# Out projections of a two-layer decoder step: additions issued one tile ahead, four PSUM bank pairs in turn, one weight split moved

## The chip, the cores and the metric

One NeuronCore of one Trainium2 chip runs the whole kernel. The metric is device time in microseconds (us) of that core, the median of several executions; lower is better. One execution was also recorded by the hardware profiler, and the rows below come from it. Engines: PE (TensorE), DVE (VectorE), ACT (ScalarE), POOL (GpSimd), SP (SyncE, here the queue of weight loads).

## What is computed

512 prompt tokens and 8 sample tokens (T = 520 columns) go through two layers of width 1024. What matters here is the end of each mixer and the start of the FFN behind it:

```python
hp = rmsnorm(yp, mix_norm[i])
...
yp = yp + jnp.concatenate([op, mem_attention(mqp, mkv_p)], axis=-1) @ w_out
...
yp = yp + 0.5 * swiglu(rmsnorm(yp, ffn_norm[i, 1]), w_ffn_in[i, 1], w_ffn_out[i, 1])
```

The mixer of layer 0 has 1024 outputs (so `w_out` is 1024 x 1024), that of layer 1 has 512 (512 x 1024). Every layer has an FFN ahead of the mixer and one behind it, so four in all, ffn(0) to ffn(3).

## The kernel before, in words

Activations lie with features on partitions: `y` is the residual, eight tiles (KT = 8) of 128 features by 520 tokens. Every product is done in three passes of split operands: a value is divided into a head (`xh`, `wh`, `acth`, rounded to the matmul's format) and a rest (`xl`, `wl`, `actl`), and `product` (line 551) sums head x head, head x rest and rest x head over `nk` tiles of the inner dimension, in two column halves of 260, so a tile of output is 6 x nk matmuls and takes two PSUM banks, a bank pair.

**Weights** come in chunks of 128 x 2048 values, numbered through the program. SP loads chunk n into `raw[n % 2]`, ACT makes the head (`split`, line 1051, semaphore `w_head`), DVE the rest (`split`, line 1342, semaphore `w_rest`), PE waits for both with `chunk_ready` and reports the chunk's last tile with `w_used`. A chunk's head may be formed when the chunk two before it has been used. In the out projection a chunk holds two output tiles in layer 0 (nk = 8) and four in layer 1 (nk = 4), so layer 0 has four such chunks and layer 1 two, `out_chunk` and `out_chunk + 1`.

**The out projection** is `tiles_out`, which each engine has in its own form, in an order written out by hand:

- PE (line 998): for each of eight output tiles m it waits for the chunk at a chunk's first tile, and, from m = 2 on, until `y_added` shows that tile m - 2 has been added, since tile m is written into that tile's bank pair (banks 0-1 and 4-5 in turn).
- DVE (line 1893): for each tile the addition of PSUM to `y` (`add_out`, line 1374), then the rest `xl` of the next norm's input (`prepare`, line 1355), which waits for ACT's `xh` of that tile; after a chunk's last tile the rest of the chunk two ahead.
- ACT (line 1301): for each tile the square into `tu` (line 1073) and the head `xh` (line 1077), both after the addition; then the weight head in the same places. The square of tile m waits until POOL has summed that of tile m - 2.
- POOL (line 1954): the running sum `ssum` of the squares.

Behind it comes the FFN. PE's first product there takes bank pair 0-1, so it waits until seven of the eight tiles have been added, and it waits for `xh` and `xl` of tile kt ahead of its kt-th group of six matmuls. After that product stand the four matmuls of `rms` (line 576), which need `ssum` of all eight tiles. The instructions of each engine run in the order written: an instruction that waits holds up all that stand behind it on that engine.

In layer 1 the second chunk of `w_out` (`out_chunk + 1`) is split ahead of `tiles_out`: its head on ACT by `weight_head(1, 1)` after `outputs_head`, its rest on DVE after `outputs_rest`. In this document the norm's input parts of tile m are called the head and the rest of tile m.

Of the kernel before, what the change touches and what calls it, by code (L numbers as in the profile page):

```python
# [26 lines left out]
ALU = mybir.AluOpType  # L27
# [5 lines left out]
KT = D // P  # L33
# [85 lines left out]
def build(nc, ins, outs):  # L119
    plan, n_chunks = chunk_plan()  # L120
    with ExitStack() as ctx:
# [22 lines left out]
        wh = placed("wh", [P, 2, CH], F32R, W_AT)  # L144
        wl = placed("wl", [P, 2, CH], F32R, W_AT + 2 * CH)
# [92 lines left out]
        def halves(x):  # L238
            return x.rearrange("p (h t) -> p h t", h=2)

        def bank2(b):
            return ps[:, b:b + 2, 0:TH]
# [48 lines left out]
        def place(all_pairs):  # L291

            group = 0
            for u, q in enumerate(all_pairs):
# [14 lines left out]
                for what in ("s", "p"):  # L309
# [14 lines left out]
                 acc=56, out_kt=4, ot0=8, out0=4, mem_q=12)]  # L324
# [46 lines left out]
        def out_tiles_per_chunk(M):  # L371
            return CH // (M["out_kt"] * P)

        def out_done(M, m):
            per = out_tiles_per_chunk(M)
            if m % per == per - 1:
                return w_used, M["out_chunk"] + m // per + 1
            return out_first, (0 if M["layer"] == 0 else 4) + m - m // per + 1
# [167 lines left out]
        def _(pe):  # L546
# [4 lines left out]
            def product(out, heads, rests, xheads, xrests, nk, before=None):  # L551

                for kt in range(nk):
                    if before is not None:
                        before(kt)
                    for i, (w, x) in enumerate(((heads, xheads), (heads, xrests), (rests, xheads))):
                        for o, moving in zip(out, x(kt)):
                            mm = pe.matmul(o, w(kt), moving, start=(kt == 0 and i == 0),  # L558
                                           stop=(kt == nk - 1 and i == 2))
                return mm  # L560
# [4 lines left out]
            def tile_of(buf, slot, t, width=2):  # L565

                return lambda kt: buf[:, slot, (kt * width + t) * P:(kt * width + t + 1) * P]

            def two_banks(b):
                return [ps[:, b + h, 0:TH] for h in range(2)]  # L570
# [427 lines left out]
            def tiles_out(M):  # L998
                per, acc, nk = out_tiles_per_chunk(M), M["acc"], M["out_kt"]

                def o_split(kt):
                    pe.wait_ge(ot_head, M["ot0"] + kt + 1)
                    pe.wait_ge(ot_rest, M["ot0"] + kt + 1)

                pe.wait_ge(rows_stored, M["layer"] + 1)
                for m in range(KT):
                    n = M["out_chunk"] + m // per
                    if m % per == 0:
                        chunk_ready(n)
                    if m >= 2:  # L1010
                        pe.wait_ge(y_added, acc + m - 1)
                    done, _ = out_done(M, m)
                    product(two_banks(4 * (m % 2)), tile_of(wh, n % 2, m % per, per), tile_of(wl, n % 2, m % per, per),
                            by_halves(acth), by_halves(actl), nk, o_split if m == 0 else None)\
                        .then_inc(done, 1)

# [27 lines left out]
        def _(act):  # L1044
# [19 lines left out]
            def prepare(norm, m, acc=None, i=None, last=False):  # L1064

                at = m if i is None else 2 * i + m
                more = 0 if i is None else 2 * i
                if acc is not None:
                    act.wait_ge(y_added, more + (acc + m + 1))
                if norm > 0 or m >= 2:  # L1070
                    act.wait_ge(ssum_done, more + (KT * norm + m - 1))
                tile = y[:, m, :] if i is None else y[:, bass.ds(at, 1), :].rearrange("p a t -> p (a t)")
                act.activation(tu[:, m % 2, :], tile, ACT.Square).then_inc(sq_ready, 1)  # L1073
                if not last:
                    gain = gains[:, norm, m:m + 1] if i is None else gains[:, norm, bass.ds(at, 1)]
                    to = xh[:, m, :] if i is None else xh[:, bass.ds(at, 1), :].rearrange("p a t -> p (a t)")
                    act.activation(to, tile, ACT.Identity, scale=gain).then_inc(x_head, 1)  # L1077
# [198 lines left out]
            def weight_head(layer, c):  # L1276
                n = mixers[layer]["out_chunk"] + c
                act.wait_ge(r_used, last_in_place(layer, n) + 1)
                split(n)
# [21 lines left out]
            def tiles_out(M):  # L1301
                for m in range(KT):
                    prepare(M["norm"] + 1, m, M["acc"])
                    if (m + 1) % out_tiles_per_chunk(M) == 0:
                        split(M["out_chunk"] + m // out_tiles_per_chunk(M) + 2)

# [20 lines left out]
            act.dma_start(outs["v_b"], b_v[:, :, :, :]).then_inc(out_written, 16)  # L1327
            attend(pairs[1][8:])
            outputs_head(B)
            weight_head(1, 1)  # L1330
            tiles_out(B)
            ffn(3)
            root(6, 0)
# [3 lines left out]
        def _(dve):  # L1337
# [7 lines left out]
            def prepare(norm, m, i=None):  # L1345

                more = 0 if i is None else 2 * i
                dve.wait_ge(x_head, more + (KT * norm + m + 1))
                if i is None:
                    tile, gain, head, rest = y[:, m, :], gains[:, norm, m:m + 1], xh[:, m, :], xl[:, m, :]  # L1350
                else:
                    at = bass.ds(2 * i + m, 1)
                    tile, head, rest = (v[:, at, :].rearrange("p a t -> p (a t)") for v in (y, xh, xl))
                    gain = gains[:, norm, at]
                dve.scalar_tensor_tensor(rest, tile, gain, head.bitcast(F32), ALU.mult, ALU.subtract)\  # L1355
                   .then_inc(x_rest, 1)
# [7 lines left out]
                        d = dve.reciprocal(rtok[0:r, cols], rtok[0:r, cols])  # L1364
                    d.then_inc(rtok_ready, 1)

            def add_out(scale, m, acc, done, count, i=None):

                more = 0 if i is None else 2 * i
                dve.wait_ge(done, more + count)  # L1370
                if acc + m > 0:
                    dve.wait_ge(y_added, more + (acc + m))
                tile = y[:, m, :] if i is None else y[:, bass.ds(2 * i + m, 1), :].rearrange("p a t -> p (a t)")
                dve.scalar_tensor_tensor(halves(tile), bank2(4 * (m % 2)), scale, halves(tile), ALU.mult, ALU.add)\  # L1374
                   .then_inc(y_added, 1)

            def memory_keys_values():
# [514 lines left out]

            def tiles_out(M):
                nk = M["out_kt"]
                for m in range(KT):
                    done, count = out_done(M, m)
                    add_out(1.0, m, M["acc"], done, count)
                    if m == 0:

                        dve.wait_ge(ot_rest, M["ot0"] + nk)  # L1900
                    prepare(M["norm"] + 1, m)
                    if (m + 1) % out_tiles_per_chunk(M) == 0:
                        split(M["out_chunk"] + m // out_tiles_per_chunk(M) + 2)

# [22 lines left out]
            attend(pairs[1][8:], None, weight_rest)  # L1927
            rows_store_b()
            outputs_rest(B)
            split(B["out_chunk"] + 1)  # L1930
            tiles_out(B)
            ffn(3)
            invert(6)
# [233 lines left out]
```

## Time and profile before

| what | value |
|---|---|
| median of 3 executions | 2201.82 us (2201.4 to 2203.38) |
| the profiled execution, first to last instruction (its span) | 2200.4 us |
| PE busy | 2099.2 us, 95% |
| DVE busy | 1002.2 us, 46% |
| ACT busy | 709.5 us, 32% |
| POOL busy | 337.4 us, 15% |
| layer 0: out projection and first FFN product | about 736 to 790 us of the span |
| layer 1: out projection and first FFN product | about 1773 to 1808 us of the span |

The profile prints no time of the profiled execution beside its span; the span is 1.4 us under the median, so the profiled execution is taken as an ordinary one. The tile names in the rows are the program's buffers; `ps` is PSUM. A row of the timeline gives start, duration, engine, line, what is written from what, and in brackets how long the engine had been idle and what ended that.

### The profile page before, as it was taken

To read this page: it belongs to the slowest core of one execution; us is meant where nothing else is said; L and a number is where in the kernel's file an instruction comes from. 1 tells how busy PE (TensorE), PEld (TensorE's weight loads), DVE (VectorE), ACT (ScalarE), POOL (GpSimd) and SP (SyncE) were. 2 spreads that over 40 slices of the span, in tenths; PEclk is the share of its full clock that TensorE was granted. 3 is DMA by queue.
4 is the path that set the end of the run, shared out by engine and by line. 5 is a ranking of instruction groups with operands and counts; after the bars stand their busy time and mean duration, and the time that the engine had idled before them with its cause. 6 is when DMAs were issued, how large, how long until landed. Compare 5 with 4: busy or idle time off the path is not lost.

```text
span 2200.4 us, 43138 instructions
## 1 busy us (share of the span) xinstructions
PE 2099.2 (95%) x17509; PEld 2000.3 (91%) x17509; DVE 1002.2 (46%) x1415; ACT 709.5 (32%) x917; POOL 337.4 (15%) x301
## 2 busy tenths in 40 slices
PE   6999999989878899999999999999998989999997
PEld 6999999977745799999999999999997679999997
DVE  7333333565895543333354333335532363333344
ACT  5332223431245433322233322223223543322232
POOL 2010011132232110100111100011421121100111
PEclk9999999999979999999999999999999999999998
DMA  5324422321553232333234233325336122223212
GB/s 212 134 79 141 167 96 96 120 64 45 178 181 90 90 127 95 119 113 118 81 134 158 91 109 124 115 68 188 103 103 226 44 78 86 82 86 110 94 62 75
DMA packets 60068, 246.58 MB, mean 112 GB/s; under 512 B 8642, under 2 KB 30538, under 8 KB 42930
## 3 DMA queue, kind: packets, MB, share of 16 engines
q1 hardware_dynamic: 58082, 212.31, 28.8%
q10 hardware_dynamic: 1872, 32.67, 4.1%
q8 instruction: 80, 1.31, 0.3%
q14 instruction: 34, 0.28, 0.0%
HBM read 234.67 MB, written 34.80 MB: 122 GB/s over the span
## 4 chain that ended last, share of the span: by engine, by line
PE 86%; DVE 7%; issue 2%; ACT 2%; SPq 1%; DMA 0%; POOL 0%; ACTq 0%; DVEq 0%; POOLq 0%
PE ps L558 80%; PE ps L770 1%; PE ps L789 1%; PE ps L749 1%; DVE tk L1800 1%; DVE wl L1342 1%; DVE tkw L1803 1%; ACT wh L1051 1%; DVE xl L1355 1%; PE ps L757 1%; DVE a_sc L1872 1%; SPq L399 0%; PE ps L949 0%; DVE pbuf L1568 0%; PE ps L989 0%
## 5 line engine op out<-in xcount | busy, mean ns | idle before, releaser
L558 PE MATMUL ps<-xh,wh 128*128 128x260 f32 x3296 | 667.1, 284 | 5.8 <-DVE memv L1395 3.6
L558 PE MATMUL ps<-xh,wl 128*128 128x260 f32 x3296 | 665.6, 284 | 0.0
L558 PE MATMUL ps<-xl,wh 128*128 128x260 f32 x3296 | 664.6, 283 | 0.0
L1342 DVE TENSOR_TENSOR wl<-raw,wh 128x2048 fp32r<-128x2048 f32 x181 | 421.0, 2326 | 322.9 <-ACT wh L1051 322.9
L558 PEld LDWEIGHTS ps<-xh,wh 128*128 128x128 f32 x3296 | 510.3, 189 | 6.8 <-DVE memv L1395 3.8
L558 PEld LDWEIGHTS ps<-xh,wl 128*128 128x128 f32 x3296 | 509.6, 189 | 0.0
L558 PEld LDWEIGHTS ps<-xl,wh 128*128 128x128 f32 x3296 | 508.4, 189 | 0.0
L1051 ACT ACTIVATE wh<-raw 128x2048 fp32r<-128x2048 f32 x181 | 344.9, 1906 | 347.4 <-PE ps L558 296.5
L558 PE MATMUL ps<-acth,wh 128*128 128x260 f32 x1600 | 323.3, 283 | 10.2 <-DVE actl L1890 7.6
L558 PE MATMUL ps<-actl,wh 128*128 128x260 f32 x1600 | 323.5, 284 | 0.0
L558 PE MATMUL ps<-acth,wl 128*128 128x260 f32 x1600 | 322.5, 283 | 0.0
L1964 POOL TENSOR_TENSOR actl<-tg,acth 128x520 f32 x88 | 116.2, 1320 | 1193.0 <-ACT acth L1128 1193.0
L1126 ACT ACTIVATE tg<-tg 128x520 f32<-128x520 f32 x88 | 56.3, 640 | 638.1 <-DVE tg L1435 638.1
L558 PEld LDWEIGHTS ps<-acth,wh 128*128 128x128 f32 x1600 | 247.7, 189 | 11.7 <-issue 9.4
L558 PEld LDWEIGHTS ps<-acth,wl 128*128 128x128 f32 x1600 | 247.6, 189 | 0.0
L558 PEld LDWEIGHTS ps<-actl,wh 128*128 128x128 f32 x1600 | 247.5, 189 | 0.0
L1435 DVE TENSOR_TENSOR tg<-ps,rstd 128x520 f32<-128x520 f32 x88 | 61.6, 700 | 397.7 <-PE ps L558 397.7
L1374 DVE SCALAR_TENSOR_TENSOR y<-ps,y 128x520 f32 (+1 forms) x80 | 55.9, 698 | 182.8 <-PE ps L558 182.8
L1954 POOL TENSOR_TENSOR ssum<-ssum,tu 128x520 f32<-128x520 f32 x49 | 67.5, 1378 | 218.4 <-ACT tu L1073 217.5
L1073 ACT ACTIVATE tu<-y 128x520 f32<-128x520 f32 (+1 forms) x56 | 35.7, 638 | 186.6 <-DVE y L1374 183.6
L1994 POOL TENSOR_SCALAR tg<-ident,stats 128x128 f32<-128x128 f32 x96 | 58.9, 625 | 229.6 <-DVE stats L1576 229.6
L1355 DVE SCALAR_TENSOR_TENSOR xl<-y,gains,xh 128x520 fp32r<-128x520 f32 (+1 forms) x48 | 59.1, 1242 | 59.8 <-ACT xh L1077 59.8
(264 smaller groups left out, 1604.4 us busy)
## 6 DMA issues: line engine op xcount, KB each, us to landing
raw<-in_w_ffn_in SPq DMA_DIRECT2D x88, 1024.0 KB, 4.8
raw<-in_w_ffn_out SPq DMA_DIRECT2D x32, 768.0 KB, 4.3
raw<-in_w_ffn_out SPq DMA_DIRECT2D x32, 640.0 KB, 3.9
raw<-in_w_in_b SPq DMA_DIRECT2D x10, 1024.0 KB, 5.0
raw<-in_w_in_a SPq DMA_DIRECT2D x9, 1024.0 KB, 4.9
out_state<-in_state ACTq DMA_DIRECT2D x8, 1022.0 KB, 5.9
ring_w<-in_kpool SPq DMA_DIRECT2D x48, 128.0 KB, 2.3
raw<-in_w_mem SPq DMA_DIRECT2D x4, 1024.0 KB, 7.0
```

The lines of the kernel that those rows point to most:

```text
L558: mm = pe.matmul(o, w(kt), moving, start=(kt == 0 and i == 0), stop=(kt == nk - 1 and i == 2))
L749: mm = pe.matmul(psf[:, at:at + w], b_tiles[2 * g + q["tile"]][rows, every], b_tiles[6 + 2 * g + q["tile"]][rows, keys], start=True, stop= ...
L1051: act.activation(wh[:, n % 2, :], raw[:, n % 2, :], ACT.Copy).then_inc(w_head, 1)
L1073: act.activation(tu[:, m % 2, :], tile, ACT.Square).then_inc(sq_ready, 1)
L1126: act.activation(tg[:, b, :], tg[:, b, :], ACT.Silu).then_inc(silu_ready, 1)
L1342: dve.tensor_tensor(wl[:, n % 2, :], raw[:, n % 2, :], wh[:, n % 2, :].bitcast(F32), ALU.subtract)\
L1355: dve.scalar_tensor_tensor(rest, tile, gain, head.bitcast(F32), ALU.mult, ALU.subtract)\
L1374: dve.scalar_tensor_tensor(halves(tile), bank2(4 * (m % 2)), scale, halves(tile), ALU.mult, ALU.add)\
L1435: dve.tensor_tensor(halves(tg[:, b, :]), bank2(4 * b), halves(rstd[:, :]), ALU.mult)\
L1954: pool.tensor_tensor(ssum[:, :], ssum[:, :], tu[:, m % 2, :], ALU.add).then_inc(ssum_done, 1)
L1964: pool.tensor_tensor(actl[:, at, :].rearrange("p a t -> p (a t)"), tg[:, b, :], acth[:, at, :].rearrange("p a t -> p (a t)").bitcast(F32), ...
L1994: d = pool.tensor_scalar(diag[:, u % 2, h, :], ident[:, :], stats[:, 3, col:col + 1], None, ALU.mult)
```

## The change

Three things are edited, all around `tiles_out`:

1. PE writes tile m into bank pair 2*(m % 4), so four pairs (all eight banks) are used in turn, and it waits, from m = 4 on, for the addition of tile m - 4. DVE reads each tile from the same pair.
2. On DVE the addition of tile m + 1 is issued ahead of the rest of tile m.
3. In layer 1 the split of the second chunk of `w_out` is moved, on ACT and on DVE, from ahead of `tiles_out` to just after tile 0's head and rest.

```diff
@@ PE, tiles_out
-                    if m >= 2:
-                        pe.wait_ge(y_added, acc + m - 1)
+                    if m >= 4:
+                        pe.wait_ge(y_added, acc + m - 3)
                     done, _ = out_done(M, m)
-                    product(two_banks(4 * (m % 2)), tile_of(wh, n % 2, m % per, per), tile_of(wl, n % 2, m % per, per),
+                    product(two_banks(2 * (m % 4)), tile_of(wh, n % 2, m % per, per), tile_of(wl, n % 2, m % per, per),
@@ ACT, tiles_out
                     prepare(M["norm"] + 1, m, M["acc"])
+                    if m == 0 and M["layer"] == 1:
+                        weight_head(1, 1)
@@ ACT, program
             outputs_head(B)
-            weight_head(1, 1)
             tiles_out(B)
@@ DVE, add_out
-                dve.scalar_tensor_tensor(halves(tile), bank2(4 * (m % 2)), scale, halves(tile), ALU.mult, ALU.add)\
+                dve.scalar_tensor_tensor(halves(tile), bank2(4 * (m % 2) if bank is None else bank), scale, halves(tile), ALU.mult, ALU.add)\
@@ DVE, tiles_out
+                def add(m):
+                    done, count = out_done(M, m)
+                    add_out(1.0, m, M["acc"], done, count, bank=2 * (m % 4))
+                add(0)
+                dve.wait_ge(ot_rest, M["ot0"] + nk)
                 for m in range(KT):
-                    done, count = out_done(M, m)
-                    add_out(1.0, m, M["acc"], done, count)
-                    if m == 0:
-                        dve.wait_ge(ot_rest, M["ot0"] + nk)
+                    if m + 1 < KT:
+                        add(m + 1)
                     prepare(M["norm"] + 1, m)
+                    if m == 0 and M["layer"] == 1:
+                        split(M["out_chunk"] + 1)
                     if (m + 1) % out_tiles_per_chunk(M) == 0:
                         split(M["out_chunk"] + m // out_tiles_per_chunk(M) + 2)
@@ DVE, program
             outputs_rest(B)
-            split(B["out_chunk"] + 1)
             tiles_out(B)
```

Layer 1's `tiles_out` on DVE before, from the last rest of the attention's output (`actl`) to the fifth addition (`y<-ps,y`), with `wl` a weight chunk's rest and `xl` a tile's rest:

```order
L1890 TENSOR_TENSOR actl<-ot,acth 128x520 x4
L1342 TENSOR_TENSOR wl<-raw,wh 128x2048
L1374 SCALAR_TENSOR_TENSOR y<-ps,y 128x520
L1355 SCALAR_TENSOR_TENSOR xl<-y,gains,xh 128x520
L1374 SCALAR_TENSOR_TENSOR y<-ps,y 128x520
L1355 SCALAR_TENSOR_TENSOR xl<-y,gains,xh 128x520
L1374 SCALAR_TENSOR_TENSOR y<-ps,y 128x520
L1355 SCALAR_TENSOR_TENSOR xl<-y,gains,xh 128x520
L1374 SCALAR_TENSOR_TENSOR y<-ps,y 128x520
L1355 SCALAR_TENSOR_TENSOR xl<-y,gains,xh 128x520
L1342 TENSOR_TENSOR wl<-raw,wh 128x2048
L1374 SCALAR_TENSOR_TENSOR y<-ps,y 128x520
```

The same place with the change (its lines are one higher):

```order
L1891 TENSOR_TENSOR actl<-ot,acth 128x520 x4
L1375 SCALAR_TENSOR_TENSOR y<-ps,y 128x520 x2
L1356 SCALAR_TENSOR_TENSOR xl<-y,gains,xh 128x520
L1343 TENSOR_TENSOR wl<-raw,wh 128x2048
L1375 SCALAR_TENSOR_TENSOR y<-ps,y 128x520
L1356 SCALAR_TENSOR_TENSOR xl<-y,gains,xh 128x520
L1375 SCALAR_TENSOR_TENSOR y<-ps,y 128x520
L1356 SCALAR_TENSOR_TENSOR xl<-y,gains,xh 128x520
L1375 SCALAR_TENSOR_TENSOR y<-ps,y 128x520
L1356 SCALAR_TENSOR_TENSOR xl<-y,gains,xh 128x520
L1343 TENSOR_TENSOR wl<-raw,wh 128x2048
```

The first weight rest moved behind the additions of tiles 0 and 1 and tile 0's rest; every further addition stands one tile earlier than the rest that it stood behind, and the first FFN chunk's rest now stands behind the addition of tile 4.

On ACT in layer 1, the only difference (`wh` is a weight chunk's head, `tu` and `xh` the square and the head of a tile):

```order
 L1274 ACTIVATE acth<-ot 128x520 x4
-L1051 ACTIVATE wh<-raw 128x2048
-L1073 ACTIVATE tu<-y 128x520
-L1077 ACTIVATE xh<-y,gains 128x520
+L1073 ACTIVATE tu<-y 128x520
+L1077 ACTIVATE xh<-y,gains 128x520
+L1051 ACTIVATE wh<-raw 128x2048
 L1073 ACTIVATE tu<-y 128x520
 L1077 ACTIVATE xh<-y,gains 128x520
```

The second chunk's head moved behind the square and head of tile 0. PE's matmuls stand in the same order as before.

## Rows read from the trace of the kernel before

**Rows 1.** The page: span, busy time by engine, chain by engine (us, share of span).
```profile
span 2200.4 us, 43138 instructions
...
PE 2099.2 (95%) x17509; PEld 2000.3 (91%) x17509; DVE 1002.2 (46%) x1415; ACT 709.5 (32%) x917; POOL 337.4 (15%) x301
...
PE 86%; DVE 7%; issue 2%; ACT 2%; SPq 1%; DMA 0%; POOL 0%; ACTq 0%; DVEq 0%; POOLq 0%
```

**Rows 2.** Windows: busy us of each engine (instructions), granted clock, DMA share.
```profile
739.06:790.19 51.13, 51.13 (x426) 51.01 (x425) 27.57 (x23) 20.05 (x22) 9.79 (x8) 1.00 0.24 83
1773.19:1777.80 4.61, 4.61 (x26) 4.61 (x26) 3.75 (x4) 2.51 (x3) 0.00 (x0) 0.63 0.01 2
1776.71:1808.25 31.54, 28.86 (x231) 27.94 (x231) 19.79 (x19) 14.96 (x19) 9.79 (x8) 1.00 0.19 68
1808.25:2125.20 316.95, 316.95 (x2643) 316.95 (x2642) 118.42 (x102) 88.56 (x78) 27.72 (x21) 1.00 0.26 89
```

**Rows 3.** Timeline of PE, layer 1's out projection: start, us, what, [idle before <-releaser].
```profile
1777.68 0.40 PE L558 MATMUL ps<-acth,wh 128*128 128x260 f32 x2
...
1794.08 0.51 PE L558 MATMUL ps<-acth,wh 128*128 128x260 f32 x2 [1.90 <-DVE y L1374]
...
1797.30 0.52 PE L558 MATMUL ps<-acth,wh 128*128 128x260 f32 x2
...
1800.53 0.52 PE L558 MATMUL ps<-xh,wh 128*128 128x260 f32 x2
...
1806.46 0.48 PE L558 MATMUL ps<-xh,wh 128*128 128x260 f32 x2 [0.63 <-DVE xl L1355]
...
1807.25 1.04 PE L576 MATMUL ps<-ssum,ones 128*128 128x260 f32 x4
```

**Rows 4.** Chain that ended last, one tile of layer 1: start us, us, what.
```profile
1796.56 0.69 DVE y L1374
...
1797.31 0.52 issue
1797.83 0.72 ACT xh L1077
...
1798.61 1.18 issue
```

**Rows 5.** Timeline of DVE, layer 0's out projection: tiles 3 and 7.
```profile
760.61 0.70 DVE L1374 SCALAR_TENSOR_TENSOR y<-ps,y 128x520 f32<-128x520 f32 x1 [2.16 <-PE ps L558]
...
783.62 0.70 DVE L1374 SCALAR_TENSOR_TENSOR y<-ps,y 128x520 f32<-128x520 f32 x1 [2.17 <-PE ps L558]
```

**Rows 6.** Timeline of DVE, layer 1: second chunk's split; the rest of tile 5.
```profile
1775.73 2.29 DVE L1342 TENSOR_TENSOR wl<-raw,wh 128x2048 fp32r<-128x2048 f32 x1 [0.86 <-ACT wh L1051]
...
1798.57 1.29 DVE L1355 SCALAR_TENSOR_TENSOR xl<-y,gains,xh 128x520 fp32r<-128x520 f32 x1 [1.33 <-ACT xh L1077]
```

**Rows 7.** Timeline of ACT, layer 1: the head of one weight chunk.
```profile
1789.19 1.90 ACT L1051 ACTIVATE wh<-raw 128x2048 fp32r<-128x2048 f32 x1
```

**Rows 8.** Timeline of DVE at the start of the program.
```profile
37.53 2.60 DVE L1342 TENSOR_TENSOR wl<-raw,wh 128x2048 fp32r<-128x2048 f32 x1
40.06 5.91 DVE L1355 SCALAR_TENSOR_TENSOR xl<-y,gains,xh 128x520 fp32r<-128x520 f32 x4
```

**Rows 9.** Timeline of POOL at the start of the program, one sum alone.
```profile
38.13 3.17 POOL L1954 TENSOR_TENSOR ssum<-ssum,tu 128x520 f32<-128x520 f32 x1
```

**Rows 10.** Timeline of POOL, layer 1: one sum of squares.
```profile
1798.00 1.31 POOL L1954 TENSOR_TENSOR ssum<-ssum,tu 128x520 f32<-128x520 f32 x1 [1.92 <-ACT tu L1073]
```

**Rows 11.** All executions of four lines: ns min/median/max, first and last start.
```profile
L1342 DVE TENSOR_TENSOR wl<-raw,wh x181: 2269/2293/3396, 7.6 to 2172.0; 128x2048 fp32r<-128x2048 f32 x181
L1355 DVE SCALAR_TENSOR_TENSOR xl<-y,gains,xh x48: 747/1232/1804, 30.5 to 1805.0; 128x520 fp32r<-128x520 f32 x24, - x24
L1374 DVE SCALAR_TENSOR_TENSOR y<-ps,y x80: 684/700/701, 199.3 to 2183.2; 128x520 f32 x54, 128x520 f32<-128x520 f32 x26
L1954 POOL TENSOR_TENSOR ssum<-ssum,tu x49: 1277/1311/3167, 31.2 to 2184.7; 128x520 f32<-128x520 f32 x49
```

More of the change, by code:

```diff
@@ L1365, in invert, with add_out @@
                     d.then_inc(rtok_ready, 1)
-            def add_out(scale, m, acc, done, count, i=None):
+            def add_out(scale, m, acc, done, count, i=None, bank=None):
                 more = 0 if i is None else 2 * i
```

## The prediction

> **What bounds the kernel now.** I read the page first. PE is busy 2099.2 of 2200.4 us and has 86% of the chain that ended last [rows 1]: a change in another engine's order is worth what it takes out of PE's idle time, and no more. So the second view is windows of PE's time. In layer 0 the stretch from a warm PE in tile 0 to the first matmul behind the FFN's rms has no idle time, 51.13 us busy of 51.13; in layer 1 the same stretch lasts 31.54 us with 28.86 busy; the FFN behind it is full again, 316.95 of 316.95 [rows 2]. The reader is to see that only one of the two out projections can give anything.
>
> The third view, PE's timeline in layer 1, shows where: tile 1 begins at 1777.68; tile 6 waited 1.90 us for an addition; tiles 6 and 7 and the FFN's first product then begin 3.22 and 3.23 us apart, though 24 matmuls need less; and the last six matmuls of that product waited 0.63 us for the last tile's rest [rows 3]. The fourth view, the chain, shows the 3.23 us: the addition 0.69, then the square on ACT (0.52 until the head starts), the head 0.72, and 1.18 us of the rest before the next addition [rows 4]. DVE issues an addition only behind the previous tile's rest, which waits for ACT: one trip round DVE and ACT per tile, 3.23 us, against PE's 2.88. The stretch between tiles 3 and 4 holds a weight split besides, and this is what emptied PE's two-tile lead.
>
> **The sum.** PE's pace first: 316.95 us for 2643 matmuls is 0.120 us each [rows 2], so 2.88 us for a tile of layer 1 (24 matmuls) and 5.76 for one of layer 0 or an FFN product of this kind (48). The layer 0 window holds 7 x 48 + 34 + 48 = 418 product matmuls and 4 of rms without a gap. The layer 1 window holds 7 x 24 + 8 + 48 = 224 and the same 4. Without a gap it would last 51.13 - 194 x 0.120 = 27.9 us. It lasts 31.54 [rows 2]: **3.7 us** are all there is to have. The timeline agrees: seven tiles from 1777.68 would put the FFN's product at 1797.8 instead of 1800.53 (2.7 us), and from 1800.53 its 48 matmuls would end at 1806.3 while rms began at 1807.25 (1.0 us) [rows 3].
>
> Does the changed order reach it? I lay out layer 1 anew, PE without gaps: tile m from 1777.68 + 2.88(m - 1), an addition possible some 0.2 us after the tile's end. Durations: addition 0.70 (never over 0.701 in 80), rest 0.75 alone and up to 1.80 beside POOL's sum, split 2.29 at the median [rows 11], ACT 0.52 and 0.72 for square and head [rows 4], a weight head 1.90 [rows 7].
>
> - Tile 0: addition 1777.9 to 1778.6. ACT has its square and head by 1779.9 and then forms the moved weight head to 1781.8. DVE is held by the addition of tile 1, possible from 1780.8, to 1781.5, then tile 0's rest to 1782.2, then the moved split to 1784.5. Tile 4, the first to need that chunk, begins at 1786.3: 1.8 us spare. Before, this split ran from 1775.73 while PE was in tile 0 [rows 6]; there it cost nothing, and here it costs nothing either.
> - Tiles 2 to 4: additions at 1784.5, 1786.6 and 1789.5, each followed by the rest of the tile before. The first FFN chunk's split follows tile 3's rest, 1790.9 to 1793.2; it is needed at 1797.8.
> - Tiles 5 to 7: the addition of tile 5 comes 1 us late, at 1793.2, that of tile 6 at 1795.2, on time, and that of tile 7 at 1798.1. ACT delivers tile 7's head at 1800.1; its rest, beside POOL's sum, is done by 1801.4. PE needs it for its last six matmuls at 1797.8 + 42 x 0.120 = 1802.8: 1.4 us spare. POOL's sum is done by 1800.9, and rms needs it at 1803.6.
> - The bank pairs: with four of them, tile m waits for the addition of tile m - 4, at least 5 us old in this layout. PE's wait costs nothing.
>
> So all 3.7 us go, and behind rms PE is full until 2125 [rows 2], whose work is the same and only begins earlier. The weight load that follows the moved split is released 6.5 us later than before but is not needed for another 15; its cover is that lead.
>
> **Layer 0** I cost at zero. There the addition of tile m + 1 waits for a tile of 5.76 us, and rests and three of the four remaining splits now stand behind it: the split for tile 4 was free to start after tile 1 was added, and now waits for tile 2. PE paces the additions at (783.62 - 760.61) / 4 = 5.75 us [rows 5]. Behind an addition at the start of PE's tile m, the rest (0.65 of engine time) and the split (2.29) end 3.8 us into it, and the chunk is needed 5.76 us in: 1.9 us spare, three times. ACT's order is unchanged there. What is late next is nothing, as long as those 1.9 us last.
>
> Profiled span: 2200.4 - 3.7 = 2196.7. The median of the runs stands 1.4 us above the span, so **2198.1 us**, 0.17% less. A measurement of this kernel can tell about 0.2%, 4.4 us, from no change; the whole gain lies under that.
>
> **A cost between bounds.** DVE and POOL get in each other's way. The rest of tile 5 took from 1798.57 to 1799.86, 1.29 us, where POOL's sum ended at 1799.31 [rows 6, 10]: it moved only once POOL was done. It goes the other way too: at the start of the program a split of 2.60 us began at 37.53 and the sum that POOL began at 38.13 took 3.17 us instead of 1.31; four rests in a row there took 5.91 us [rows 8, 9, 11]. With the change the splits come close behind additions, when POOL sums. At the least it costs DVE nothing more than now. At the most every rest takes 1.80 and both splits 3.40 (the maxima of rows 11): 8 x 0.70 + 8 x 1.80 + 2 x 3.40 = 26.8 us of DVE from 1777.9, so the last rest at 1804.7 instead of 1802.8, and 1.9 of the 3.7 us are lost. I take nothing lost, since the rows of this very stretch (1.29 for a rest, 2.29 for both splits) are the nearer ones and leave 1.4 us spare.
>
> The Trainium skill (SBUF — State Buffer, section "Who interferes with whom") has a rule that speaks against this change: a VectorE instruction with two SBUF inputs and a GpSimd instruction that reads SBUF exclude each other for the whole instruction, whichever comes first. Additions, which read PSUM and one SBUF tile, would be free of it, rests and splits not. The trace agrees with both halves (0.701 at most for additions, 1.80 for rests) [rows 11].
>
> **Rivals.**
> - **A, the blocked pair eats part of the gain.** A split on DVE holds up POOL's sum, ACT's square of two tiles later waits for that sum, and the last head comes late. For: rows 8 and 9. Against: in my layout the sums behind the two splits would end at 1785.7 and 1794.3, and ACT wants them at 1787.3 and 1795.8. It gives, by the bounds above, 1.8 to 3.5 us: 2198.3 to 2200.0. 16%.
> - **B, layer 0 pays.** The split for tile 4, for tile 6 and for the FFN's first product ends after PE wants it. Price: three times what it is late. If tile 1's rest takes 1.80, the split 2.60, and a sum of 1.31 goes in between, it ends 0.22 + 0.70 + 1.80 + 1.31 + 2.60 = 6.6 us into the tile, 0.9 late: 2.6 us in all, gain 1.1. The change turns slower than before from 1.23 us late each (3.7 / 3), and slower by over 0.2% from 2.7 us (8.1 / 3): 2206.2 or more. Against: PE's 5.76 us tile leaves both POOL and DVE half idle in layer 0 (27.57 and 9.79 of 51.13 us busy) [rows 2]. 4%, of it 3% slower by over 0.2%.
> - **C, more than PE's gaps.** PE starts layer 1's tiles partly at its lower level of 1.2 GHz: over the first 4.61 us the granted clock was 0.63, and 26 matmuls took what 38 do at the full 2.4 GHz [rows 2], 1.5 us lost. Where in its work the clock rises may differ between executions. If it falls out well in the runs, 2196.6; badly, 2199.6. The good side is 10%.
> - **D, nothing moves:** another wait ends the chain, for example the second FFN product's chunk, whose split comes after tile 7's rest: to about 1804.1, needed at 1810.3. 3%, at 2201.8.
>
> **How the numbers follow.** The forecast has 67%; some 8 of those points lie over 0.2% by scatter alone (0.7 us from 3.7 to 4.4; the three runs span 2.0 us). With C that makes 0.19 faster, and I give 0.22 for gains I have not seen; slower by over 0.2% 0.03; the remainder, 0.75, is within 0.2%. The range reaches down to C, rounded to 2196.5, and up to the worst of A, 2200.0 plus 0.2 for the scatter: 2200.2. It leaves out B and D and the tails.
>
> **What would show it.** In the profile of the changed kernel: the layer 1 window at 27.9 us and PE busy all of it; the FFN's rms near 1803.6; the moved split on DVE ending about 1784.5 and tile 4 on time; the last rest ending before 1802.8; no gap of PE in layer 0, whose splits end 1.9 us ahead of tiles 4 and 6. It is wrong if PE shows a wait for `w_rest` at tile 4 of either layer, if rests of 1.80 us are the rule and the last of them ends PE's wait, or if the stretch behind rms changes in length.

## The result, and the profile after

| | before | changed |
|---|---|---|
| median of 10 executions each | 2200.93 us (2198.54 to 2203.92) | 2196.34 us (2193.42 to 2197.75) |
| ratio, 95% interval | | 0.9975 (0.9967 to 0.9983) |
| profiled execution, span | 2200.4 us | 2191.4 us |

The change is faster, by 4.6 us between the medians and by 5.5 us after the ratio. Forecast were 3.7. The page of the changed kernel (span; busy us by engine; the chain by engine):

```profile
span 2191.4 us, 43136 instructions
...
PE 2094.7 (96%) x17509; PEld 1997.7 (91%) x17509; DVE 995.3 (45%) x1415; ACT 709.4 (32%) x917; POOL 347.8 (16%) x301
...
PE 88%; DVE 7%; issue 2%; ACT 1%; SPq 1%; DMA 0%; POOL 0%; ACTq 0%; DVEq 0%; POOLq 0%
```

Nine microseconds between two spans are more than the change is worth, so the first thing to do is to cut both profiles at the same places of the program. A few marks do: the square roots behind each rms on ACT, the first score matmul of layer 1's attention and the first matmul of its out projection on PE.

| stage (us) | before | changed |
|---|---|---|
| start, to the first square root | 58.0 | 56.1 |
| first FFN | 384.4 | 384.4 |
| layer 0: mixer, to its out projection | 293.5 | 293.6 |
| layer 0: out projection, first FFN product, rms | 54.35 | 54.22 |
| two FFNs | 765.9 | 765.9 |
| layer 1: projections into the mixer | 119.1 | 119.1 |
| layer 1: attention | 97.9 | 94.9 |
| layer 1: out projection, first FFN product, rms | **35.14** | **31.19** |
| last FFN and the final norm | 392.1 | 392.0 |

3.95 us are gone from the stage that the change edits. Another 3.0 are gone from layer 1's attention and 1.9 from the start of the program, where nothing was changed, and the first experiments ask whether that is scatter. The windows of the changed kernel (busy us of PE, weight load, DVE, ACT, POOL, then granted clock, DMA share, GB/s), answering to [rows 2]:

```profile
737.15:788.42 51.27, 51.27 (x427) 51.15 (x426) 23.85 (x23) 20.25 (x23) 15.70 (x8) 1.00 0.25 83
1768.24:1799.36 31.12, 31.12 (x246) 31.00 (x246) 21.01 (x22) 17.37 (x22) 14.25 (x8) 0.95 0.21 69
1771.35:1799.36 28.01, 28.01 (x234) 27.89 (x232) 19.32 (x19) 16.67 (x20) 14.25 (x8) 1.00 0.23 76
1799.36:2116.10 316.74, 316.74 (x2641) 316.74 (x2640) 117.59 (x101) 88.55 (x78) 27.71 (x21) 1.00 0.27 89
```

The first, third and fourth are the stretches of [rows 2] again: layer 0 full, 51.27 for 51.13; layer 1 now full too, 28.01 of 28.01 where it was 28.86 of 31.54 (it begins two matmuls earlier here, where the clock has risen); and the FFN behind it of nearly the same length, 316.74 for 316.95. From its very first matmul (second row) the stage has no idle time of PE: the 1.90 and 0.63 us of [rows 3] have no row any more. DVE in that stage:

```profile
1772.74 0.70 DVE L1375 SCALAR_TENSOR_TENSOR y<-ps,y 128x520 f32<-128x520 f32 x1 [2.81 <-PE ps L558]
1776.04 0.70 DVE L1375 SCALAR_TENSOR_TENSOR y<-ps,y 128x520 f32<-128x520 f32 x1 [2.60 <-PE ps L558]
1776.66 0.75 DVE L1356 SCALAR_TENSOR_TENSOR xl<-y,gains,xh 128x520 fp32r<-128x520 f32 x1
1777.33 2.29 DVE L1343 TENSOR_TENSOR wl<-raw,wh 128x2048 fp32r<-128x2048 f32 x1
1779.53 0.69 DVE L1375 SCALAR_TENSOR_TENSOR y<-ps,y 128x520 f32<-128x520 f32 x1
1780.14 1.20 DVE L1356 SCALAR_TENSOR_TENSOR xl<-y,gains,xh 128x520 fp32r<-128x520 f32 x1
1781.36 0.70 DVE L1375 SCALAR_TENSOR_TENSOR y<-ps,y 128x520 f32<-128x520 f32 x1
...
1784.22 0.70 DVE L1375 SCALAR_TENSOR_TENSOR y<-ps,y 128x520 f32<-128x520 f32 x1 [1.15 <-PE ps L558]
...
1785.51 2.29 DVE L1343 TENSOR_TENSOR wl<-raw,wh 128x2048 fp32r<-128x2048 f32 x1
1787.71 0.69 DVE L1375 SCALAR_TENSOR_TENSOR y<-ps,y 128x520 f32<-128x520 f32 x1
...
1792.82 0.70 DVE L1375 SCALAR_TENSOR_TENSOR y<-ps,y 128x520 f32<-128x520 f32 x1 [1.50 <-PE ps L558]
...
1794.85 1.29 DVE L1356 SCALAR_TENSOR_TENSOR xl<-y,gains,xh 128x520 fp32r<-128x520 f32 x1 [0.66 <-ACT xh L1077]
```

Against [rows 4]: the addition at 1776.04 waits for PE ("2.60 <-PE") and for nothing of ACT's. The moved weight rest runs 1777.33 to 1779.62, where it stood at 1775.73 before the first addition [rows 6]. The last addition waits for PE (1.50), and the last rest is done at 1796.14. From 1771.35, late in tile 0, the whole stage took 28.01 us; 27.9 had been worked out, for two matmuls fewer.

```profile
1774.18 0.62 POOL L1958 COPY ssum<-tu 128x520 f32<-128x520 f32 x1 [13.10 <-ACT tu L1073]
1777.50 3.28 POOL L1961 TENSOR_TENSOR ssum<-ssum,tu 128x520 f32<-128x520 f32 x1 [2.70 <-ACT tu L1073]
...
1785.76 3.20 POOL L1961 TENSOR_TENSOR ssum<-ssum,tu 128x520 f32<-128x520 f32 x1 [1.51 <-ACT tu L1073]
...
1794.27 1.31 POOL L1961 TENSOR_TENSOR ssum<-ssum,tu 128x520 f32<-128x520 f32 x1 [1.56 <-ACT tu L1073]
```

A sum of squares that starts just behind a split takes 3.28 and 3.20 us instead of 1.31 [rows 10]: the splits at 1777.33 and 1785.51 held it up. The sums behind and between them took 1.31 to 1.54. PE waited for none of them. One row of ACT's reads as if it had: the square of tile 6, at 1790.69, is put down to POOL ("1.00 <-POOL ssum"). But it needs only the sum of tile 4, which had ended at 1788.96, while the addition of tile 6 ended at 1790.65: it waited for the addition.

Layer 0, around tiles 2 and 3:

```profile
752.95 0.70 DVE L1375 SCALAR_TENSOR_TENSOR y<-ps,y 128x520 f32<-128x520 f32 x1 [4.32 <-PE ps L558]
753.57 0.75 DVE L1356 SCALAR_TENSOR_TENSOR xl<-y,gains,xh 128x520 fp32r<-128x520 f32 x1
754.24 2.28 DVE L1343 TENSOR_TENSOR wl<-raw,wh 128x2048 fp32r<-128x2048 f32 x1
758.70 0.70 DVE L1375 SCALAR_TENSOR_TENSOR y<-ps,y 128x520 f32<-128x520 f32 x1 [2.18 <-PE ps L558]
```

The split ends at 756.52 and DVE idles until tile 3's last matmul, where tile 4 begins (758.50): 2.0 us spare, where 1.9 had been worked out. The rest at 753.57 took 0.75 us. In this stage seven of the eight rests now take that, where before seven took 1.28 to 1.30: the new order runs them while POOL has no sum.

### The profile page after: what moved, and what is told of

Same layout as the page of the kernel before. It is cut to its first block, busy times and chain, and to the rows that moved or that the text cites. A ratio compares the mean times of both kernels' runs of the same rounds, so it can differ in the third digit from the quotient of the medians.

```text
span 2191.4 us, 43136 instructions
## 1 busy us (share of the span) xinstructions
PE 2094.7 (96%) x17509; PEld 1997.7 (91%) x17509; DVE 995.3 (45%) x1415; ACT 709.4 (32%) x917; POOL 347.8 (16%) x301
## 3 DMA queue, kind: packets, MB, share of 16 engines
q8 instruction: 80, 1.31, 0.3%
## 4 chain that ended last, share of the span: by engine, by line
PE 88%; DVE 7%; issue 2%; ACT 1%; SPq 1%; DMA 0%; POOL 0%; ACTq 0%; DVEq 0%; POOLq 0%
PE ps L558 81%; PE ps L770 1%; PE ps L789 1%; DVE wl L1343 1%; PE ps L749 1%; DVE tk L1801 1%; DVE tkw L1804 1%; PE ps L757 1%; DVE xl L1356 1%; DVE a_sc L1873 1%; PE ps L949 0%; SPq L399 0%; DVE pbuf L1569 0%; PE ps L989 0%; ACT wh L1051 0%
## 5 line engine op out<-in xcount | busy, mean ns | idle before, releaser
L1961 POOL TENSOR_TENSOR ssum<-ssum,tu 128x520 f32<-128x520 f32 x49 | 77.9, 1591 | 203.2 <-ACT tu L1073 202.3
L1128 ACT ACTIVATE acth<-tg 128x520 f32 x88 | 56.2, 639 | 77.1 <-DVE tg L1442 77.1
```

The costliest lines, as they stand in the source:

```text
L1128: act.activation(acth[:, bass.ds(2 * i + b, 1), :].rearrange("p a t -> p (a t)"), tg[:, b, :], ACT.Copy).then_inc(act_head, 1)
L1961: pool.tensor_tensor(ssum[:, :], ssum[:, :], tu[:, m % 2, :], ALU.add).then_inc(ssum_done, 1)
```

## The experiments

Twelve runs, each timed against the kernel before on its own chip. Stages are read from each one's profile; "stretch" is the bold row above.

**Do the two extra pieces belong to the change?** First both kernels unchanged once more, each as a run of its own; the changed one later a third time.

> The unchanged kernel as a run of its own, to see what the comparison makes of no change and how far two profiles of one kernel differ stage by stage. Theory T1 (the change gains 3.7 us in layer 1's out projection and first FFN product, and nothing else; what lies beyond 3.7 in the first comparison and in the first pair of profiles is scatter between executions): ratio within 0.9990 to 1.0010; the stretch from PE's first out-projection matmul of layer 1 to the square root behind rms again 35.1 us within 0.3; the start of the program and layer 1's attention differ from the first profile by up to 3 us. Theory T2 (the change also shortens layer 1's attention, through the place of the moved instructions): attention of layer 1 again 97.9 us within 0.5, the start may differ.

> The changed kernel as a run of its own. T1: 3.7 to 4.0 us faster than before (ratio about 0.9983), out projection stretch of layer 1 again 31.2 us within 0.3, attention of layer 1 anywhere from 94 to 99 us. T2: 5 to 7 us faster (0.9975 or less), attention of layer 1 again 94.9 us within 0.5.

> The changed kernel once more, beside the three above on their chip. T1: ratio to before 0.9983 within 0.0009; layer 1's stretch 31.2 us within 0.3.

Measured: the kernel before against itself 1.0004 (0.9995 to 1.0012); the changed one 0.9983 (0.9974 to 0.9992) and 0.9986 (0.9976 to 0.9995). Stretch: 35.14 for the kernel before, 31.38 and 31.36 for the changed one. Attention of layer 1: 97.9 for the kernel before, but 97.75 and 99.15 for the changed one, so T2 falls. The start of the program took from 55.2 to 59.3 us over all profiles, with no order in it. Four windows of layer 1's attention, which no kernel here edits, show what scatters: of the kernel before, of the changed one, of the one with layer 0 alone changed (e4) and of the one with the split not moved (e7):

```profile
1675.31:1773.19 97.88, 83.78 (x945) 56.48 (x945) 36.99 (x138) 50.73 (x125) 20.89 (x32) 0.95 0.39 139
```
```profile
1673.39:1768.24 94.85, 81.24 (x944) 55.03 (x945) 36.96 (x138) 50.69 (x125) 20.89 (x32) 0.98 0.40 143
```
```profile
1675.02:1776.53 101.51, 86.42 (x944) 58.36 (x945) 37.13 (x138) 50.62 (x125) 20.82 (x32) 0.92 0.39 134
```
```profile
1678.92:1773.15 94.23, 80.53 (x944) 55.12 (x945) 36.98 (x138) 50.69 (x125) 20.90 (x32) 1.00 0.40 144
```

101.51, 97.88, 94.85 and 94.23 us go with a granted clock of 0.92, 0.95, 0.98 and 1.00, while DVE, ACT and POOL are busy for nearly the same time in all four and PE for 86.42 down to 80.53 us. Over the other profiles the order is looser (97.64 us at 0.93 in e6, 97.49 at 0.98 in e9), so the clock goes with most of these 7 us and is not shown to be all of them. The first comparison's 5.5 us are taken as 3.7 and scatter of this kind; two further comparisons give 3.7 and 3.1.

**Which layer?**

> All three edits in layer 1 alone, layer 0 as before. T1: all of the gain, the same time as the whole change (3.7 to 4.0 us, ratio 0.9983 within 0.0005), layer 1's stretch 31.2 us. T2: the same too, 5 to 7 us. If layer 0 had its own part (third theory, T3), less: 2 to 3 us.

> Four bank pairs and the additions one tile ahead in layer 0 alone; layer 1 and its split as before. T1: no difference, ratio 1.0000 within 0.0005, PE without a gap in layer 0, its rests and splits later but in time. T3: 1 to 2 us faster. The forecast's rival B would show as slower by 1 us or more with PE waiting at tiles 4 and 6 of layer 0.

The edit in both is a condition on the layer, in PE's and DVE's `tiles_out`:

```diff
-                    if m + 1 < KT:
+                    if ahead and m + 1 < KT:
                         add(m + 1)
+                    elif not ahead and m > 0:
+                        add(m)
```

Layer 1 alone: 0.998 (0.997 to 0.999), stretch 31.38. Layer 0 alone: 0.9999 (0.999 to 1.0008), stretch 35.15, and its own stage 54.7 against 54.4, within what that stage shows over all profiles without repeats (54.2 to 55.7). T1 holds, T3 falls: all of the gain is in layer 1, and layer 0 pays nothing.

**Which of the three edits?**

> Four bank pairs alone (tiles in pair m % 4, PE waits for the addition of tile m - 4); additions and the split of the second chunk where they were. T1 (DVE's order, one trip of 3.23 us round DVE and ACT per tile, is what bound layer 1, and not the bank pairs): no gain, ratio 1.0000 within 0.0008; the eighth addition of layer 1 at the same distance from the first as before (24.97 us), PE's waits for additions gone but all of them given back in the FFN's first product, whose last six matmuls wait for the last rest; stretch again 35.1 us. T4 (the bank pairs were the bound): most of 3.7 us gained, stretch 31 to 32 us.

> Additions one tile ahead alone, with two bank pairs and the split of the second chunk ahead of the tiles as before. T1: the whole gain, 3.7 us (ratio 0.9983 within 0.0008), stretch of layer 1 31.2 to 31.5 us, since tile m's addition needs only to be done before tile m + 2 begins, which it is by 2 us. T4: little gain, stretch over 34 us, PE waiting for additions at tiles 2 to 7.

> The change without the move of the second chunk's split (it stays ahead of layer 1's tiles). T1: the same as the whole change, ratio 0.9983 within 0.0008, stretch 31.2 us within 0.3; the split runs beside PE's tile 0. If the move matters (T5: moving it out of the way of the first addition is part of the gain), 0.5 us or more less gain.

> Only the split of layer 1's second chunk moved behind tile 0's head and rest, additions in their old order. T1: it now stands in the DVE-ACT trip of 3.23 us per tile, so the second addition comes 3.2 us later and all behind it with it: 3.2 us slower than before (ratio 1.0015 within 0.0008), stretch 38.3 us within 0.4. T5: equal or faster than before.

Each edit on its own, against the kernel before:

```diff
# e5: four bank pairs alone
-                    if m >= 2:
-                        pe.wait_ge(y_added, acc + m - 1)
+                    if m >= 4:
+                        pe.wait_ge(y_added, acc + m - 3)
...
# e6: additions ahead alone, on two bank pairs
+                    if m + 1 < KT:
+                        add(m + 1)
                     prepare(M["norm"] + 1, m)
...
# e8: the split's move alone (DVE; ACT likewise)
                     prepare(M["norm"] + 1, m)
+                    if m == 0 and M["layer"] == 1:
+                        split(M["out_chunk"] + 1)
```

| kernel | ratio (95%) | stretch |
|---|---|---|
| four bank pairs alone (e5) | 1.0009 (1.0000 to 1.0018) | 35.75 |
| additions ahead alone, two pairs (e6) | 0.9989 (0.9980 to 0.9999) | 31.36 |
| the change, split not moved (e7) | 0.9981 (0.9972 to 0.9990) | 31.21 |
| split moved alone (e8) | 1.0018 (1.0009 to 1.0027) | 38.20 |

The stretch settles it: additions ahead give the whole of it, 3.8 us, with two bank pairs as well as with four, and with the split in either place. (By its ratio e6 gains 2.4 us, 1.4 short of the stretch's gain; the ratio's interval, 0.2 to 4.4 us, takes in 3.8. Its profile has no idle time of PE in the stage, below, so the difference is put down to the scatter of the other stages, which was not shown for that run in particular.) T4 and T5 fall.

```profile
1771.83:1803.11 31.28, 31.28 (x245) 31.16 (x246) 20.40 (x22) 17.36 (x22) 11.91 (x8) 0.95 0.20 68
```

The split's move alone costs 3.06 us, as T1 has it. DVE's timeline there:

```profile
1776.53 0.70 DVE L1375 SCALAR_TENSOR_TENSOR y<-ps,y 128x520 f32<-128x520 f32 x1 [2.99 <-PE ps L558]
1778.63 0.76 DVE L1356 SCALAR_TENSOR_TENSOR xl<-y,gains,xh 128x520 fp32r<-128x520 f32 x1 [1.41 <-ACT xh L1077]
1780.36 2.29 DVE L1343 TENSOR_TENSOR wl<-raw,wh 128x2048 fp32r<-128x2048 f32 x1 [0.97 <-ACT wh L1051]
1782.57 0.69 DVE L1375 SCALAR_TENSOR_TENSOR y<-ps,y 128x520 f32<-128x520 f32 x1
```

The split sits between tile 0's rest and the second addition (1782.57), in the one trip round DVE and ACT that paces the stage; with additions ahead the same move is free. The three edits are not independent: the move is only harmless beside the second edit.

The bank pairs alone are the surprise: not merely no gain, but 0.6 us lost in the profiled stretch (the ratio's interval, 1.0000 to 1.0018, reaches down to no change). PE and its granted clock in that kernel:

```profile
1802.75 0.54 PE L558 MATMUL ps<-xh,wh 128*128 128x260 f32 x2 [2.58 <-DVE y L1374]
...
1810.13 1.04 PE L576 MATMUL ps<-ssum,ones 128*128 128x260 f32 x4
```

```profile
1800.00:1802.75 2.75, 0.17 (x2) 0.00 (x1) 1.87 (x2) 0.81 (x3) 1.28 (x1) 1.00 0.01 3
1802.75:1806.00 3.25, 3.25 (x16) 3.25 (x17) 1.89 (x2) 1.29 (x3) 1.30 (x1) 0.55 0.00 0
```

With four pairs PE runs through all eight tiles and then waits 2.58 us in one piece for the seventh addition. The FFN's product then starts at a granted clock of 0.55, 16 matmuls in 3.25 us, and becomes a bound of its own: the stretch is 0.6 us longer although the last addition stands where it stood, 24.91 us behind the first against 24.97. Before, the same waiting was in pieces of at most 1.90 us [rows 3] and the clock stayed at 1.00 from 1776.71 on [rows 2].

It would be easy to read this as "one long wait lowers the clock, several short ones do not". The profile of e4, whose layer 1 is that of the kernel before, speaks against it. The same wait for an addition at tile 6, and the 4 us behind it:

```profile
1797.43 0.51 PE L558 MATMUL ps<-acth,wh 128*128 128x260 f32 x2 [1.89 <-DVE y L1375]
```
```profile
1797.43:1801.43 4.00, 4.00 (x20) 4.00 (x21) 1.89 (x2) 2.04 (x4) 1.39 (x2) 0.57 0.76 262
```

Here a wait of 1.89 us was followed by a granted clock of 0.57, and the stretch was 35.15 us all the same. In e8 one of 2.89 us at tile 6 was followed by 0.57 too, and its stretch was as forecast. What the lower level costs is decided by the place: tile 6's addition comes some 2.6 us after the tile's last matmul (an estimate from the rows before: the tile starts at 1794.08 and lasts 2.88, an addition is possible 0.2 later, and this one ran at 1799.79), so slow matmuls there hold up nothing. The FFN's product in e5 had less to spare, 0.7 to 1.0 us: at full speed it would have ended at 1808.5, and its last six matmuls need a rest that ended at 1808.52; the rms began 0.9 us behind that rest in the kernel before. Slow matmuls there show. That the lower level in e5 made its 0.6 us is argued from these rows; whether four bank pairs bring it on in every execution is not shown.

**How much spare time is there?** The rests of some tiles are computed again and again ahead of themselves.

> The change with idle work put on DVE to measure its spare time: in layer 0 the rests of tiles 1, 3 and 5 are computed twice more ahead of themselves, in layer 1 that of tile 6 four times more (each about 0.8 us with its wait). T1: layer 0 has 1.96 us spare ahead of each of three splits, so 1.6 us cost nothing there and its stage stays within 0.3 us of the changed kernel's; in layer 1 the last rest may be 2.9 us later before PE waits, so 3.2 us cost 0.3 us (stretch 31.5 to 31.8). If DVE is the bound somewhere after all (T6), each repeated rest shows in full: layer 0's stage 1.6 to 4.8 us longer, layer 1's 3.2.

> The same with four repeats in layer 0 and eight in layer 1. T1: layer 0's splits come 3.2 us later, 1.2 us too late, three times, so its stage is 3 to 5 us longer, with PE waiting at tiles 4 and 6 and at the FFN's first product; layer 1's stretch is 3.6 us longer (34.8 to 35.2), all of it in front of the last twelve matmuls of the FFN's first product; in time 6.5 to 9 us slower than the change, so 3 to 5 us slower than before. T6: 9.6 us in layer 0 and 6.4 in layer 1.

```diff
+                    times = (2 if m in (1, 3, 5) else 0) if M["layer"] == 0 else (4 if m == 6 else 0)
+                    for _ in range(times):
...
+                        chain(dve.scalar_tensor_tensor(xl[:, m, :], y[:, m, :], gains[:, M["norm"] + 1, m:m + 1],
+                                                       xh[:, m, :].bitcast(F32), ALU.mult, ALU.subtract))
+                        settle()
                     prepare(M["norm"] + 1, m)
```

The few: 0.9997 (0.9987 to 1.0007) against the kernel before, layer 0's stage 57.3, stretch 33.20. Both are worse than expected. PE in layer 0 and DVE in layer 1:

```profile
760.48 0.48 PE L558 MATMUL ps<-acth,wh 128*128 128x260 f32 x2 [0.69 <-issue]
...
772.91 0.47 PE L558 MATMUL ps<-acth,wh 128*128 128x260 f32 x2 [0.69 <-issue]
...
785.25 0.48 PE L558 MATMUL ps<-xh,wh 128*128 128x260 f32 x2 [0.59 <-issue]
```

```profile
1801.54 4.29 DVE L1910 SCALAR_TENSOR_TENSOR xl<-y,gains,xh 128x520 fp32r<-128x520 f32 x4
1805.86 1.43 DVE L1356 SCALAR_TENSOR_TENSOR xl<-y,gains,xh 128x520 fp32r<-128x520 f32 x2
```

Each repeat with its wait is 0.79 us, as planned, but in each place one of the string (a repeat, or the rest itself) met POOL's sum and took 1.9 us, 1.7 in layer 0's third place: in layer 1 four repeats and the rest itself took 4.3 + 0.7 us. So the repeats delayed layer 0's splits by 2.7, 2.7 and 2.5 us, not 1.6, and PE came 0.85, 0.85 and 0.75 us late, start to start (idle 0.69, 0.69 and 0.59 in the rows): that leaves 1.8 to 1.9 us spare, where 1.9 had been worked out. In layer 1 the rest of tile 6 was 4.3 us later and PE stood 1.75: 2.6 us spare, in front of the group of tile 6, which comes before that of the last rest. The expectation had the spare time about right (1.96 us in layer 0, and 2.9 in layer 1, there counted to the last rest) and the price of a repeat wrong: what was written as 0.8 us is up to 1.9 beside a sum of POOL's. T6 would have had the repeats in full, 2.5 to 2.7 us three times in layer 0, where the stage is 2.6 us longer than in the changed kernel's third run (54.7); it falls.

The many: 1.0059 (1.0044 to 1.0074), some 12.5 us slower than before; layer 0's stage 65.3, stretch 38.13. Against the changed kernel on the same chip that is 15.7 us, far beyond the 6.5 to 9 expected. PE's waits in layer 0, then windows behind each of them and behind the wait in layer 1:

```profile
762.57 0.48 PE L558 MATMUL ps<-acth,wh 128*128 128x260 f32 x2 [2.29 <-issue]
...
778.11 0.47 PE L558 MATMUL ps<-acth,wh 128*128 128x260 f32 x2 [2.28 <-issue]
...
792.25 0.48 PE L558 MATMUL ps<-xh,wh 128*128 128x260 f32 x2 [2.40 <-issue]
```

```profile
762.30:766.50 4.20, 3.93 (x20) 3.96 (x21) 1.44 (x3) 3.06 (x3) 1.30 (x1) 0.59 0.68 228
778.00:782.00 4.00, 3.89 (x32) 3.92 (x33) 1.29 (x3) 3.07 (x3) 1.31 (x1) 1.00 0.69 223
792.00:797.50 5.50, 5.25 (x31) 5.28 (x32) 4.32 (x5) 4.34 (x4) 1.30 (x1) 0.69 0.56 191
1820.00:1823.50 3.50, 3.27 (x14) 3.20 (x15) 2.96 (x3) 0.00 (x0) 0.00 (x0) 0.50 0.02 5
```

Three waits of 2.3 to 2.4 us make 7.0, and the stage is 10.6 us longer: behind the first and the third PE ran at 0.59 and 0.69 of its clock, behind the second at 1.00. The same in layer 1: a wait of 4.54 us, a granted clock of 0.50 behind it, and a stretch 6.8 us longer. (The two add up to 17.4 us by single profiles, against 15.7 between the medians.) What was expected of DVE is there, dearer by the sums of POOL's as in e9, and on top of it the clock.

**A version that goes further.** PE starts an out projection on DVE's first rest `actl`, though two thirds of the products of tile 0 need only ACT's heads.

> A version that may beat the change: tile 0 of both out projections takes all products with the output's heads first (head x head and rest of the weights x head) and those with its rests after them, so that PE starts on ACT's first head instead of DVE's first rest. T1 (PE bounds everything behind, so what it starts earlier is gained in full): 0.7 to 0.8 us in each layer, 1.5 us in all, ratio to before about 0.9976 against 0.9983 of the change; the wait of PE ahead of its first out-projection matmul 0.75 us shorter. Rival: the heads come too slowly for PE (0.54 us each), or the products are begun earlier but at the lower clock for as much longer, and nothing is gained.

```diff
+                for kt in range(nk):
+                    head_ready(kt)
+                    for i, w in enumerate((heads, rests)):
+                        for o, moving in zip(out, xheads(kt)):
+                            pe.matmul(o, w(kt), moving, start=(kt == 0 and i == 0), stop=False)
+                for kt in range(nk):
+                    rest_ready(kt)
+                    for o, moving in zip(out, xrests(kt)):
+                        mm = pe.matmul(o, heads(kt), moving, start=False, stop=(kt == nk - 1))
```

0.9976 (0.9967 to 0.9986). PE ahead of layer 1's out projection in the changed kernel, and then in this one:

```profile
1764.08 1.09 PE L959 MATMUL ps<-ident,work 128*128 128x128 f32 x8 [0.86 <-DVE ot L1595]
1768.24 0.77 PE L558 MATMUL ps<-acth,wh 128*128 128x260 f32 x2 [3.07 <-DVE actl L1891]
```

```profile
1768.24 1.09 PE L972 MATMUL ps<-ident,work 128*128 128x128 f32 x8 [0.86 <-DVE ot L1611]
1771.67 0.48 PE L568 MATMUL ps<-acth,wh 128*128 128x260 f32 x2 [2.34 <-ACT acth L1290]
```

The wait for `actl` of 3.07 us has become one of 2.34 for `acth`, 0.73 less, in both layers, and no other wait took its place. That is 1.5 us. The profile holds something more, the whole stretch in one window:

```profile
1771.67:1801.61 29.94, 29.94 (x246) 29.82 (x247) 21.76 (x23) 18.11 (x24) 14.27 (x8) 1.00 0.21 71
```

It is 29.94 us where the changed kernel's three profiles have 31.19 to 31.38, since PE ran it at a granted clock of 1.00 from its first matmul instead of 0.95: some 1.3 us more. Whether this order brings that or only this execution had it, one profile can't tell. By the medians on one chip the version is 2.7 us faster than the changed kernel (2194.91 against 2197.60). The two intervals against the kernel before overlap, so the earlier start is shown, and the gain in time is likely and its size open.

## Why the prediction was right, and where it was not

- **What bounds it**, one trip round DVE and ACT per tile of layer 1, holds: changing the order of the additions alone gives the whole gain (e6), the bank pairs alone give nothing (e5).
- **The 3.7 us** hold. The stretch lost 3.95 us in the first profile and 3.76 and 3.78 in the other two; in the first, PE's first 25 steps from matmul to matmul took 4.42 us against 4.61 before (12 of them at the lower level's full 0.22 us against 14), which is the other 0.2; in the other two they took 4.60 and 4.58. Three ratios, 0.9975, 0.9983 and 0.9986, are 4.1 us on average.
- **The layout** of the changed stage holds nearly row by row. The moved split ends 1.8 us ahead of tile 4 on paper and 1.5 in the profile (1779.62 and 1781.15), and PE did not wait; the last rest comes 23.4 us after the first addition in the profile (1772.74 to 1796.14) and 23.5 on paper.
- **Layer 0 at zero** holds (e4: 0.9999), and its 1.9 us spare were measured twice, directly (2.0) and by filling them (1.9).
- **The moved split at zero** holds, and e8 shows that it holds only together with the second edit. The bank pairs cost nothing in the change and give nothing.
- **Rival A**: its mechanism is there, sums of 3.28 and 3.20 us behind the splits, and its price was zero: the first long sum ended at 1780.78 and the second at 1788.96, and the squares that need them began at 1782.09 and 1790.69. The Trainium skill (SBUF — State Buffer, section "Who interferes with whom") has the pair exclude each other for the whole instruction, whichever comes first; the trace agrees in the main: the sum that started 0.17 us behind a split of 2.29 grew by 1.97, and the rest that met that sum took 1.20 instead of 0.75. Rival B did not come; e9 and e10 are what it would have looked like. Rival D did not either. Rival C did not come in the stage it was named for, as the 4.42 to 4.60 us above show (at the full clock 25 steps take 25 x 0.120 = 3.0); e11's stretch of 29.94 us is what its good side looks like.
- **What failed is the step from the gain to the time**, in two terms: the base to which the 3.7 us were applied, and the scatter allowed below it. The base was the median of three executions, 2201.82 (the span 2200.4 plus 1.4). Ten give 2200.93, so it was 0.9 us high, and 3.7 less than the better base is 2197.2. Nor was the profiled execution an ordinary one: in all others on record the time stands 1.9 to 2.05 us above the span, so its own was about 2202.4 (an estimate), 1.5 over the median of ten. The other 0.9 us are scatter: the range's lower end took in rival C, 1.5 us of clock in the out projection, and nothing below it, while its upper end was given scatter of 0.2. In single profiles layer 1's attention alone varies by 7 us, three medians of the changed kernel were 2196.34, 2198.68 and 2197.60, and the first fell 0.16 under the range; either of the others would have been inside it. By the same step "within 0.2%" was given 0.75 and a gain over 0.2% 0.22: the first comparison gave 0.25%, the two others 0.17 and 0.14. So 3.7 us stand, and on which side of 4.4 a single comparison falls was the scatter's doing.

## What to carry to other kernels

Where an engine paces a loop because one of its instructions waits for another engine's answer to the one before, issue the next iteration's first instruction ahead of that wait; more buffers gave nothing here (e5), since the engine's order was the bound and not the buffer. Before moving a filler instruction into such a loop, ask whether it lands in the trip or beside it: the same split cost 3.06 us in the one and nothing in the other. And when a gain is some microseconds, compare it stage by stage: a span differed by 9.0 us where the edited stage differed by 3.95. Before a forecast of such a gain is given a range, measure the base more than three times: here it alone moved by 0.9 us.

## What the runs showed of the hardware

**PE's clock after a wait.** The length of a wait did not tell whether the granted clock fell behind it. Inside a busy stretch, waits of 1.90 us (before) and 1.89 (e1) left it at 1.00; one of 1.89 at the same place in e4 was followed by 0.57. Of the three of 2.28 to 2.40 in e10 two were followed by the lower level. Those of 2.58 (e5), 2.89 (e8) and 4.54 us (e10) were. Ahead of layer 1's out projection, behind the sparse end of the attention, a wait of 3.07 to 3.08 us came with the lower level in all thirteen profiles that have it, and the one of 2.34 in e11 did not. What decides it stays open. What it costs depends on the place: nothing in e4, where PE had some 2.6 us to spare, and 0.6 us in e5, where it had 0.7 to 1.0.

**DVE and POOL.** A sum of POOL's that started just behind a weight split took 3.28 and 3.20 us instead of 1.31; a rest beside a sum took 1.10 to 1.9 us instead of 0.75; an addition, with one operand in PSUM, stayed at 0.70. So the place of an instruction in the order sets its price as well as its start.
